# Weighted rows of the second expert table are summed through diagonal matrices

### What does this kernel compute?

```python
def block(xb):
    ...
    g = jax.nn.softmax(cv, axis=-1)
    act = jax.nn.gelu(jnp.einsum('td,thkd->thk', xb, peer_u[e]).astype(jnp.float32))
    return jnp.einsum('thk,thkd->td', (g * act).astype(xb.dtype), peer_v[e])
```

### Which lines change?

ScalarE no longer scales the gathered rows. It writes, for each choice, the 128x128 diagonal matrix of the 128 weights (the identity scaled by one weight per partition) into one of 8 buffers. TensorE multiplies the unscaled slot by that matrix in two products of 512 columns, which add up in the same two PSUM banks, untransposed. For the sample tile the matrix is `fold`, two 64-wide identities one above the other, so that both copies of a token add to one row. VectorE adds the banks to `x1` at the end of a tile. The parts that turned the sums back are gone, and what their waits had ordered is ordered by two other waits.

```diff
-        accT = late.view(KD, P)
+        DIAGS = 8
+        diag = late.view(DIAGS, P)
+        fold = late.view(NTOK)
...
-                   ("y0", 164, 167, 3), ("top0", 167, 178, 10), ("r2", 178, 188, MR), ("c2", 188, 230, MC), ("top1", 230, 260, 20),
-                   ("r3", 260, 268, MR), ("c3", 268, 308, MC), ("top2", 308, 345, 34), ("sel", 345, 348, 4), ("a_init", 348, 349, 2), ("y1", 349, 351, 3)]
+                   ("top0", 167, 178, 10), ("r2", 178, 188, MR), ("c2", 188, 230, MC), ("top1", 230, 260, 20),
+                   ("r3", 260, 268, MR), ("c3", 268, 308, MC), ("top2", 308, 345, 34), ("sel", 345, 348, 4), ("a_init", 348, 349, 2)]
...
+        chain_y = [(f"y{t}", P * (t + 1) + LAG + 3, P * (t + 1) + LAG + 4, 1) for t in range(NTILE - 1)]
...
-            def take_sums(t):
-                f = fetch_v(pe_ends(t)[1])
-                act.wait_ge(freed[f % NRING], f // NRING + 1)
-                hold(act, S["y_turned"], t)
-                for j in range(2):
-                    last = sc(accT[:, 4 * j:4 * j + 4, :], ps[6 + j][:].rearrange("p (c k) -> p c k", c=4), ACT.Copy)
-                last.then_inc(S["accT"], 1)
...
-                    f = fetch_v(m)
-                    r = f % NRING
                     if not on_dve(m):
-                        act.wait_ge(landed[r], 16 * (f // NRING + 1))
-                        sc(ring[:, r, :], ring[:, r, :], ACT.Copy, scale=wts[:, t % 2, n:n + 1]).then_inc(S["scaled_row"], 1)
-                if m > 0 and (m % P == 0 and m < NCOLS or m == NCOLS):
-                    take_sums((m - 1) // P)
+                        i = pe_rows(m)
+                        if i >= DIAGS:
+                            f = fetch_v(PE_ROWS[i - DIAGS])
+                            act.wait_ge(freed[f % NRING], f // NRING + 1)
+                        if t < NTILE - 1:
+                            sc(diag[:, i % DIAGS, :], ident[:], ACT.Copy, scale=wts[:, t % 2, n:n + 1]).then_inc(S["v_diag"], 1)
+                        else:
...
+                            sc(diag[:, i % DIAGS, 0:NTOK], fold[:], ACT.Copy, scale=wts[:, t % 2, n:n + 1]).then_inc(S["v_diag"], 1)
...
+            def take_sums(t):
+                n = P if t < NTILE - 1 else NTOK
+                f = fetch_v(pe_ends(t)[1])
+                dve.wait_ge(freed[f % NRING], f // NRING + 1)
+                settle()
+                for j in range(2):
+                    x1 = xall[0:n, t, 512 * j:512 * j + 512]
+                    last = v.tensor_tensor(x1, x1, ps[6 + j][0:n, :], ALU.add)
+                last.then_inc(S["summed"], 1)
...
-            v.tensor_tensor(accT[:, :, 0:NTOK], accT[:, :, 0:NTOK], accT[:, :, NTOK:2 * NTOK], ALU.add).then_inc(S["accT_s"], 1)
-            all_of(y_add(NTILE - 1))
...
-                            pe.wait_ge(S["accT"], t)
+                            pe.wait_ge(S["summed"], t)
...
-                    pe.wait_ge(S["scaled_row"], pe_rows(m) + 1)
-                    for c in range(KD):
-                        last = te.matmul(ps[6 + c // 4][:, (c % 4) * P:(c % 4 + 1) * P], ring[:, r, c * P:(c + 1) * P], ident[:], is_transpose=True,
-                                         start=(m == first and c % 4 == 0), stop=(m == final), skip_group_check=True)
+                    pe.wait_ge(S["v_diag"], pe_rows(m) + 1)
+                    pe.wait_ge(landed[r], 16 * (f // NRING + 1))
+                    w = P if t < NTILE - 1 else NTOK
+                    for j in range(2):
+                        last = te.matmul(ps[6 + j][0:w, :], diag[:, pe_rows(m) % DIAGS, 0:w], ring[:, r, 512 * j:512 * j + 512], start=(m == first), stop=(m == final))
                     last.then_inc(freed[r], 1)
...
-            all_of(y_turn(NTILE - 1))
```

More of the change, by code:

```diff
@@ L267, in program @@
             "f_sum", "f_mean", "f_root", "h_row", "h_turned", "h2T", "q_up", "q_kept", "routed", "s_kept", "f_centered", "f_exped", "chosen",
-            "dotted", "gelu", "wts", "scaled_row", "accT", "accT_s", "y_turned", "y_added", "y_out",
+            "dotted", "gelu", "wts", "v_diag", "summed", "y_out",
             "b_made", "pe_in", "c_in0", "c_in1", "c_in2", "pe_sq", "c_turned", "c_ready", "nope", "squared", "reduced", "b_scored", "b_evac",
@@ L310, in on_dve @@
             return m % 2 == 1 and m < SEQ and (112 <= k < 166 or 345 <= k < 480 or k >= SEQ)
+        PE_ROWS = [m for m in range(NCOLS) if not on_dve(m)]
         def pe_rows(m):
@@ L332, in program @@
         chain_a = [("c0b", 0, 54, MC), ("r1", 54, 62, MR), ("c1", 62, 106, MC), ("idx_in", 106, 107, 1), ("idx", 116, 160, NB * MI), ("rows", 160, 164, 6),
-                   ("y0", 164, 167, 3), ("top0", 167, 178, 10), ("r2", 178, 188, MR), ("c2", 188, 230, MC), ("top1", 230, 260, 20),
-                   ("r3", 260, 268, MR), ("c3", 268, 308, MC), ("top2", 308, 345, 34), ("sel", 345, 348, 4), ("a_init", 348, 349, 2), ("y1", 349, 351, 3)]
+                   ("top0", 167, 178, 10), ("r2", 178, 188, MR), ("c2", 188, 230, MC), ("top1", 230, 260, 20),
+                   ("r3", 260, 268, MR), ("c3", 268, 308, MC), ("top2", 308, 345, 34), ("sel", 345, 348, 4), ("a_init", 348, 349, 2)]
         at = 358
         for b in range(NB):
-            if b == NB - 2:
-                chain_a.append(("y2", at, at + 2, 3))
-                at += 2
             chain_a.append((f"a{b}", at, at + 15, MA))
             at += 15
-        chain_a += [("lat", at, at + 1, 2), ("mixS", at + 2, at + 5, 4), ("r4", at + 5, at + 12, MR), ("c4", at + 12, at + 27, MC),
-                    ("y3", 128 * 4 + LAG + 3, 128 * 4 + LAG + 6, 3)]
+        chain_a += [("lat", at, at + 1, 2), ("mixS", at + 2, at + 5, 4), ("r4", at + 5, at + 12, MR), ("c4", at + 12, at + 27, MC)]
+        chain_y = [(f"y{t}", P * (t + 1) + LAG + 3, P * (t + 1) + LAG + 4, 1) for t in range(NTILE - 1)]
         plan = [[] for _ in range(STEPS)]
-        for chain in (chain_b, chain_a):
+        for chain in (chain_b, chain_a, chain_y):
             end = 0
@@ L534, in y_store @@
             def y_store(t):
-                yield
-                yield
-                hold(sp, S["y_added"], t + 1)
+                hold(sp, S["summed"], t + 1)
                 dst = o["p_y"][t * P:(t + 1) * P, :] if t < NTILE - 1 else o["s_y"]
@@ L918, in _ @@
                         act.wait_ge(S["wts"], m // GRP + 1)
-                    f = fetch_v(m)
-                    r = f % NRING
                     if not on_dve(m):
-                        act.wait_ge(landed[r], 16 * (f // NRING + 1))
-                        sc(ring[:, r, :], ring[:, r, :], ACT.Copy, scale=wts[:, t % 2, n:n + 1]).then_inc(S["scaled_row"], 1)
-                if m > 0 and (m % P == 0 and m < NCOLS or m == NCOLS):
-                    take_sums((m - 1) // P)
+                        i = pe_rows(m)
[5 more added lines that the diff above has]
+                        else:
+                            if n == 0:
+                                act.wait_ge(S["b_made"], 1)
+                            sc(diag[:, i % DIAGS, 0:NTOK], fold[:], ACT.Copy, scale=wts[:, t % 2, n:n + 1]).then_inc(S["v_diag"], 1)
                 advance(k, parts)
@@ L1208, in _ @@
             v.memset(c_s[:, :, DC:DC + 1], 1.0)
+            v.tensor_tensor(fold[:], ident[:, 0:NTOK], ident[:, NTOK:2 * NTOK], ALU.add)
             settle()
@@ L1363, in mix_sample @@
                 yield
-            def y_add(t):
-                yield
-                dve.wait_ge(S["y_turned"], t + 1)
+            def take_sums(t):
+                n = P if t < NTILE - 1 else NTOK
+                f = fetch_v(pe_ends(t)[1])
+                dve.wait_ge(freed[f % NRING], f // NRING + 1)
                 settle()
-                for j, bank in enumerate((3, 5)):
-                    n = P if t < NTILE - 1 else NTOK
+                for j in range(2):
                     x1 = xall[0:n, t, 512 * j:512 * j + 512]
[L1372 to L1375, removed]
+                    last = v.tensor_tensor(x1, x1, ps[6 + j][0:n, :], ALU.add)
+                last.then_inc(S["summed"], 1)
             parts = {f"b{b}": mixer_b(b) for b in range(NB)}
@@ L1380, in _ @@
             parts.update({f"c{t}": choose_experts(t, 0, PH if t < 4 else PH // 2) for t in range(1, NTILE)})
-            parts.update({f"y{t}": y_add(t) for t in range(4)})
             parts.update(c0b=choose_experts(0, PH // 2, PH), idx=index(), top0=top_keys(0, 5), top1=top_keys(5, 15), top2=top_keys(15, 32), sel=chosen_keys(), a_init=a_init(), mixS=mix_sample())
@@ L1395, in _ @@
                 m = k - LAG
+                if m > 1 and (m % P == 1 and m < NCOLS or m == NCOLS + 1):
+                    take_sums((m - 2) // P)
                 if 0 <= m < NCOLS and on_dve(m):
@@ L1409, in _ @@
             over(parts)
-            dve.wait_ge(S["accT"], NTILE)
-            settle()
-            v.tensor_tensor(accT[:, :, 0:NTOK], accT[:, :, 0:NTOK], accT[:, :, NTOK:2 * NTOK], ALU.add).then_inc(S["accT_s"], 1)
-            all_of(y_add(NTILE - 1))
```

(7 more changed lines are left out.)

### Where does the old version spend its time?

One profiled execution on the slowest core, in us unless ns is written; L12 is line 12 of the kernel. 1 busy time (PEld: TensorE's weight loads), 2 busy tenths in 40 slices (PEclk: granted clock), 3 DMA queues, 4 the chain that ended last, 5 costly groups with the idle time before them and its releaser, 6 DMA issues.

```text
span 2510.2 us, 29851 instructions
## 1 busy us (share of the span) xinstructions
PE 1868.0 (74%) x9369; PEld 1366.1 (54%) x9369; DVE 1675.8 (67%) x3528; ACT 984.9 (39%) x1606; POOL 1314.2 (52%) x1156
## 2 busy tenths in 40 slices
PE   4888599992887879969869878577668756485477
PEld 2444366661665557747646755455556545364355
DVE  0434557547749866676989798998767877447642
ACT  1222333411554533435545455443434333333246
POOL 0000000007757875665876678556656777447775
PEclk9999666795998967878968989798779776585557
DMA  6000300109989999998999999898999999969998
GB/s 213 10 5 5 86 1 1 68 1 322 375 291 345 336 348 322 314 368 291 339 343 362 314 354 322 294 330 299 356 340 351 365 377 389 321 224 344 395 400 331
DMA packets 280492, 680.92 MB, mean 271 GB/s; under 512 B 69713, under 2 KB 122322, under 8 KB 280338
## 3 DMA queue, kind: packets, MB, share of 16 engines
q0 software_dynamic: 165888, 604.05, 65.6%
q1 hardware_dynamic: 109346, 65.56, 9.0%
q10 hardware_dynamic: 5104, 9.45, 1.2%
HBM read 675.19 MB, written 3.76 MB: 270 GB/s over the span
## 4 chain that ended last, share of the span: by engine, by line
PE 29%; POOL 22%; DVE 17%; issue 9%; DMA 9%; SPq 6%; ACT 3%; DVEq 2%; ACTq 1%; POOLq 0%
POOL region L564 22%; DMA region<-in_peer_v,region 6%; DVE region L1390 5%; PE ps L1428 4%; PE ps L1839 3%; PE ps L1588 3%; SPq L449 3%; SPq L442 3%; PE ps L1651 3%; PE ps L1548 2%; DVE region L1297 2%; DVEq L934 2%; DVE stat L1294 2%; PE ps L1520 2%; PE ps L1529 2%
## 5 line engine op out<-in xcount | busy, mean ns | idle before, releaser
L564 POOL DMA_INDIRECT region<-in_peer_u,region x576 | 656.5, 1140 | 837.7 <-PE ps L1548 568.6
L1839 PE MATMUL ps<-ident,region 128*128 128x128 f32 x3760 | 638.6, 326 | 352.8 <-ACT region L923 344.1
L1390 DVE SCALAR_TENSOR_TENSOR region<-region 128x1024 f32<-128x1024 f32 x576 | 702.4, 1223 | 293.0 <-DMA region<-in_peer_u,region 278.7
L564 POOL DMA_INDIRECT region<-in_peer_v,region x576 | 657.5, 1141 | 341.3 <-PE ps L1839 179.8
L923 ACT ACTIVATE region<-region 128x1024 f32<-128x1024 f32 x470 | 538.4, 1147 | 753.1 <-DMA region<-in_peer_v,region 750.3
L1839 PEld LDWEIGHTS ps<-ident,region 128*128 128x128 f32 x3760 | 522.9, 169 | 489.1 <-ACT region L923 398.7
L1651 PE MATMUL ps<-w_uk_s,region 128*128 128x512 f32 x544 | 290.7, 662 | 1.8 <-ACT region L799 1.8
L1402 DVE SCALAR_TENSOR_TENSOR xall<-region,xall 128x1024 f32<-128x1024 f32 x106 | 136.2, 1285 | 32.3 <-DMA region<-in_peer_v,region 22.3
L1651 PEld LDWEIGHTS ps<-w_uk_s,region 128*128 128x128 f32 x544 | 104.4, 214 | 80.7 <-issue 77.8
L1428 PE MATMUL ps<-region 128*128 128x512 f32 (+1 forms) x320 | 129.9, 567 | 11.4 <-ACT region L597 11.4
L799 ACT ACTIVATE region<-ps 128x512 f32<-128x512 f32 x136 | 79.3, 583 | 67.7 <-PE ps L1651 63.8
(11 more groups left out here) (285 smaller groups left out, 2539.9 us busy)
## 6 DMA issues: line engine op xcount, KB each, us to landing
region<-in_cache_b_ckv SPq DMA_DIRECT2D x128, 128.0 KB
region<-in_peer_u,region POOLq DMA_INDIRECT x576, 6.5
region<-in_peer_v,region POOLq DMA_INDIRECT x576, 6.5
region<-in_w_peer_q SPq DMA_DIRECT2D x2, 4096.0 KB, 17.9
region<-in_cache_a_k SPq DMA_DIRECT2D x128, 64.0 KB
region<-in_cache_a_v SPq DMA_DIRECT2D x128, 64.0 KB
region<-in_w_in ACTq DMA_DIRECT2D x3, 2048.0 KB, 21.3
region<-in_w_out SPq DMA_DIRECT2D x4, 1024.0 KB, 16.9
```

What stands on the lines that cost most here:

```text
L564: pool.indirect_dma_start(ring[:, r, :], None, a[table], bass.IndirectOffsetOnAxis(ap=experts[:, t, n:n + 1], axis=0)).then_inc(landed[r], 16)
L1390: v.scalar_tensor_tensor(ring[:, r, :], ring[:, r, :], 1.0, hbuf[:, t % 2, :], ALU.mult, ALU.mult, accum_out=acts[:, t % 2, n:n + 1]).then ...
L1839: last = te.matmul(ps[6 + c // 4][:, (c % 4) * P:(c % 4 + 1) * P], ring[:, r, c * P:(c + 1) * P], ident[:], is_transpose=True, start=(m == ...
```

### How fast was the old version?

| what | value |
|---|---|
| median of 3 runs | 2515.76 us (2505.49 to 2521.59) |
| profiled execution's own time | 2511.98 us |
| its span in the profile | 2510.2 us |
| PE (TensorE matmul) busy | 1868.0 us, 74% |
| DVE (VectorE) busy | 1675.8 us, 67% |
| POOL (GpSimd) busy | 1314.2 us, 52% |
| ACT (ScalarE) busy | 984.9 us, 39% |
| moved by DMA | 680.92 MB, of which 604.05 MB on the queue of the gathers |

### What happened to the run time?

Change in run time: +2.5%.

| | median | ratio to the kernel before, 95% interval |
|---|---|---|
| before | 2517.37 us (10 runs) | |
| after | 2578.11 us (10 runs, 2568.08 to 2592.04) | 1.025 [1.022, 1.028] |

What follows compares the result with a forecast made beforehand. The prediction took the gathers to pace the kernel from 569 us on, with DMA 93 to 100% busy. About 85 us gained from the hold, 55 lost, 5 lost at the end: 25 us faster, 2,490 us, range 2,420 to 2,580.

Steps and rivals of the forecast that it cites:

- The added work of TensorE: On TensorE, two float32 products of 512 columns replace eight transposes: 0.8 us more a row, about 370 us.
- The rise in the clock: On TensorE, denser work should raise the granted clock a little; no size in us was given.
- about pays for the added work: On TensorE, the 344 us it idled before rows, waiting for ScalarE, would about cover the longer products.
- The path: In the chain of waits, ScalarE's scaling has no line and the transposes 3%, 75 us, which would grow by 55 us.
- the shorter hold of a slot: In the gather ring, a slot's hold falls from 2.24 to 1.88 us on 470 rows: about 85 us gained, at most 170.
- The end: At the kernel's end, TensorE's slower row costs some 10 us for 22 rows, against 5 us of turning back saved.
- The forecast's own strongest argument against itself: In the crowded stretch to 1,600 us, TensorE cannot hide 0.8 us a step: 7% longer, 2,590 us; slower by over 1%: 0.31.

### Why was the prediction wrong?

The kernel became slower because the two products of 512 float32 columns take TensorE longer than the eight transposes did, and in the crowded stretch, where TensorE also does the sample attention, its queue then sets the pace. With the columns of the products halved and nothing else changed, the time fell from 2578.11 to 2503.08 us; with ScalarE's scaling put back and the products kept it was 2594.24 us, 78 us above the kernel before. The forecast was 2,490 us, 25 us faster than before; the measured time lies 2 us inside the upper end of its range, 2,580 us, and on the other side of no change.

- **The added work of TensorE was sized about right.** 0.8 us a row, 370 us in all, was said. At the full clock a row's products held TensorE's queue 0.85 us longer than the transposes (1.72 against 0.87 us). The rows' busy time rose by 333 us (638.6 to 971.6), and the busy time of the whole engine by 248 us: the other work took less, with the granted clock at a mean of 0.894 in place of 0.795 (the products of the sample attention went from 290.7 to 266.0 us), and the parts that turned the sums back are gone. The rise in the clock was forecast as well; it softened the loss and did not cancel it.
- **The step that failed: TensorE's idle time before rows, 344 us, "about pays for the added work".** Idle time paid only in part. Of the 344 us before, 191.8 stood in the crowded stretch (569 to 1,960 us of the span), 46.5 of them in one wait ahead of the first row, and 100.9 us lay after 2,190 us, where the sample attention is over. Nearly the same work of the crowded stretch, up to the last product of the sample attention, took 1,390 us before and 1,452 us after. Its 330 rows took 419.6 us of TensorE before and 675.1 us after, 255 us more. TensorE's other work there took 63 us less (654.1 to 590.8), at a granted clock of 0.93 in place of 0.83, and its idle time of every kind fell by 130 us (316.5 to 186.5). What is left of the 255 us is the 62 us by which the stretch grew. In its fullest part, between 1,200 and 1,300 us, TensorE was busy for 100.00 us at the full clock, and 56 gathers were issued in place of 65.
- **The path was read from the chain of before.** The transposes had 3% of that chain, 75 us, and the forecast let them grow by 55 us. Here the change moved the limit, and the rows' group went to 20% of 2,587 us. The share of the old chain did not show an engine that was close behind it: TensorE was 81% busy from 700 to 1,000 us.
- **The gain from the shorter hold of a slot was too large.** 85 us was forecast for 0.36 us less a row, half of an upper bound of 170 us that the forecast itself called mostly hidden behind DMA. The hold was also counted without the row's wait in TensorE's queue: GpSimd's waits for slots that TensorE held rose from 179.8 to 304.0 us. With ScalarE's scaling left out of the kernel before, which takes 1.15 us out of a row's path, the time fell only by 27 us (2515.93 to 2489.33); with the products in place the same stage was worth 16 us (2594.24 against 2578.11). The same two runs tell the hold of a slot from the load on TensorE: 1.15 us more of hold cost 16 to 27 us, while 0.85 us more of TensorE's queue a row cost 75 to 89 us (75 from half the columns to the whole, 78 and 89 from the transposes to the products, with ScalarE's scaling in both kernels and in neither).
- **The end was about right.** From the last gather of `peer_u` to the end the kernel took 47.2 us before (2,463.0 to 2,510.2) and 52.6 us after (2,534.5 to 2,587.1); a net loss of 5 us was forecast.
- **The forecast's own strongest argument against itself was the right one.** It said that the crowded stretch cannot hide the longer row and stretches by 7%, to 2,590 us in all. The mechanism is the one that the runs show. That its time came within 12 us is in part luck: it let the stretch end at 1,600 us, and the measured one, from 569 us to the last product of the sample attention near 2,020 us, grew by 62 us, 4.5%.

What stays open: of the 77 us between the two profiled spans, 15 were lost behind the crowded stretch, and about 5 of these are the end. One wait was seen at the border of the sample tile, where TensorE stood 5.6 us for VectorE to take the sums out of the banks and GpSimd then 4.6 us for a slot; what that placement costs in all was not tried.

### What carries over to other kernels?

A float32 product is not cheap because it has fewer instructions: here two wide products for eight transposes lowered the count and raised the rows' time on the engine by half. Before work is moved onto an engine, look at its busy share in short windows of the crowded stretch, and count only the idle time there; idle time in another stage does not pay for work added in this one. In this kernel the engine that was 81% busy and had few lines in the chain of waits was the next limit, and half as much work again in one of its groups made it the first.

### What did the runs show of the hardware?

In the kernel after, at the granted clock of 1.00 around 1,237 us, a row's two products held TensorE's queue for 1.72 us (from their first start at 1237.30 to the next instruction's at 1239.02), so a float32 product of 512 columns takes 0.86 us. In the kernel with 256 columns in each product, also at 1.00, they held it for 0.87 us (1236.18 to 1237.05), 0.43 us a product: half the columns took half the time. The rows' busy time fell only by a third there (971.6 to 651.1 us), over a span whose mean granted clock was 0.796 in place of 0.894. Eight float32 transposes of 128x128 held the queue for 0.87 us at 1.00 in the kernel before (1235.86 to 1236.73), 0.11 us each. The Trainium skill ("FP8 and Floating Point Precision", TensorE Precision Notes) says that true float32 goes through the array in four passes; by that an estimate of 4 x 512 columns, at one column a clock and 2.4 GHz, gives 0.85 us, and the trace agrees with its 0.86.

Transposes alone reached the full clock. In the kernel before, TensorE ran nothing but transposes from 2,300 to 2,502 us. Between 2,300 and 2,360 us, where it was busy for 23.62 of 60 us, the granted clock was 0.50 and eight transposes took 1.97 us to the end of the last; between 2,484 and 2,502 us (112 records, 15.3 us busy) it was 1.00 and they took 1.09 us. The Trainium skill ("TensorE: Matmul & The Clock Gate", Part 4: PE-mode transpose) says that the raised clock does not engage in the transpose mode; this trace says otherwise for float32, and the measurement decides.
